# A decoder trunk on eight cores: how the last pass adds its gated embedding and stores its output

## The edit

In the last pass only: SyncE stores the residual X (two chunks a transfer) once the MLP's result has been added to it (`store_base`). VectorE no longer runs `mul` and `add_ple` there; `scale_ple` multiplies a chunk by its gain and by 1/sqrt in one operation, in place, in float32. GpSimd's queue then issues eight transfers a tile that add the chunk to the output in memory (`accum_op=ALU.add`, float32), each after its chunk is scaled and after the tile's residual is stored. TensorE computes tile B's last four projections after its last four gates instead of between them, and ScalarE runs gates 6 and 7 together, loads the table for Ln and squares chunks 4 to 7 after that. The kernel ends when the accumulating transfers have landed.

```diff
--- before.py
+++ after.py
@@ -297,6 +297,7 @@
         s_cst, s_xh, s_w0 = sem("cst"), sem("xh"), sem("w0first")
         s_x0 = [[sem("x0%s%d" % (n, d)) for d in range(4)] for n in "AB"]
         s_x1, s_out = [sem("x1A"), sem("x1B")], [sem("outA"), sem("outB")]
+        s_base, s_acc = [sem("baseA"), sem("baseB")], [sem("accA"), sem("accB")]
         s_early = [[sem("early%s%d" % (n, h)) for h in range(2)] for n in "AB"]
         s_p = [Sig(sem("pA"), 1, 16), Sig(sem("pB"), 1, 16)]
         s_ws, s_bs, s_bv = (Sig(sem(n), 1, 16) for n in ("ws", "bs", "bv"))
@@ -328,7 +329,7 @@
         dSum, dT4, dT3 = sig("dSum", PARTS_PER), sig("dT4", [0, 4, 4, 4]), sig("dT3", [0, 4, 4, 4])
         dT1, dT7, dT6 = (sig(n, [0, 4, 4, 4]) for n in ("dT1", "dT7", "dT6"))
         dW = sig("dW", [0, 32, 32, 32])
-        dM, dR, dE, dEp = pair("dM", 12), pair("dR", 16), pair("dE", 8), pair("dEp", 3)
+        dM, dR, dE, dEp = pair("dM", [12, 12, 12, 8]), pair("dR", 16), pair("dE", 8), pair("dEp", 3)
         dInit, dVb = sig("dInit", [3, 0, 0, 0]), pair("dVb", 8, v_halo)
         dWs, dMask, dFold = sig("dWs", [3, 3, 0, 0]), sig("dMask", [8, 8, 0, 0]), sig("dFold", [16, 16, 0, 0])
         dHh, dNmr, dGh = sig("dHh", [9, 0, 0, 0]), sig("dNmr", 1), sig("dGh", [16, 0, 0, 0])
@@ -577,6 +578,12 @@
                     for oc in range(8):
                         if oc == 2:
                             sums(A, p + 1, PRE)
+                        proj(oc)
+                elif s == B:
+                    for oc in range(4):
+                        proj(oc)
+                    rows("G", mG, s, p, 4, block(p, GATE1), xb, ready, ends, g.cbs)
+                    for oc in range(4, 8):
                         proj(oc)
                 else:
                     for oc in range(4):
@@ -1128,11 +1135,9 @@
                     squares(B, p, PLE, 2)
                     gate(B, p, 5)
                     squares(B, p, PLE, 3)
-                    gate(B, p, 6)
-                    squares(B, p, PLE, 4)
-                    gate(B, p, 7)
-                    squares(B, p, PLE, 5, 6, 7)
+                    gate(B, p, 6, 7)
                     ln_table()
+                    squares(B, p, PLE, 4, 5, 6, 7)
                 rsqrt(B, p, PLE)
 
         def vector_program(e):
@@ -1398,6 +1403,16 @@
                 xv = T.X[:, d0:d0 + 2, a - T.xoff: b - T.xoff]
                 e.tensor_tensor(out=xv, in0=xv, in1=T.f(O_UNITS[j], d0, a, b, 2), op=ALU.add).then_inc(
                     dR[s].hit(p, (0 if j == MIX else 4) + d0 // 2), 1)
+
+            def scale_ple(s, p, *every):
+
+                g, T = SPAN[p][s], S[s]
+                q.wait_ge(*aRs[s](p, 7))
+                for dc in every:
+                    q.wait_ge(*dE[s](p, dc))
+                    y = T.f(PLE_O, dc, *g.r)
+                    e.scalar_tensor_tensor(out=y, in0=y, scalar=cv(g.l, V_POSTPLE, dc), in1=T.rb(*g.r), op0=ALU.mult,
+                                           op1=ALU.mult).then_inc(dR[s].hit(p, 8 + dc), 1)
 
             def add_ple(s, p, *every):
                 g, T = SPAN[p][s], S[s]
@@ -1760,9 +1775,9 @@
                 gated(A, p, 6, 7)
                 mul(B, p, FFO, 6)
                 add(B, p, FFO, 6)
-                mul(A, p, PLE, 0)
-                mul(A, p, PLE, 2)
                 if p + 1 < NPASS:
+                    mul(A, p, PLE, 0)
+                    mul(A, p, PLE, 2)
                     add_ple(A, p, 0, 1, 2, 3)
                     mul(A, p, PLE, 4)
                     mul(A, p, PLE, 6)
@@ -1772,20 +1787,11 @@
                     gated(B, p, 4, 5, 6, 7)
                     h_norm(A, p + 1, 4, 5, 6, 7)
                 else:
-                    add_ple(A, p, 0, 1)
-                    gated(B, p, 0, 1)
-                    mul(A, p, PLE, 4)
-                    gated(B, p, 2)
-                    mul(A, p, PLE, 6)
-                    gated(B, p, 3)
-                    add_ple(A, p, 2, 3)
-                    gated(B, p, 4)
-                    add_ple(A, p, 4, 5)
-                    gated(B, p, 5, 6, 7)
-                    add_ple(A, p, 6, 7)
-            for d0 in (0, 2, 4, 6):
-                mul(B, NPASS - 1, PLE, d0)
-            add_ple(B, NPASS - 1, *range(8))
+                    scale_ple(A, p, 0, 1, 2, 3)
+                    gated(B, p, 0, 1, 2, 3)
+                    scale_ple(A, p, 4, 5, 6, 7)
+                    gated(B, p, 4, 5, 6, 7)
+            scale_ple(B, NPASS - 1, *range(8))
 
         def gpsimd_program(e):
             q = Waiter(e)
@@ -1840,6 +1846,15 @@
                 if j in PARTS_AT[p]:
                     load_part(p, PARTS_AT[p][j])
 
+            p = NPASS - 1
+            for s in (A, B):
+                t = SPAN[p][s].t
+                q.wait_ge(s_base[s], 16 * 4)
+                for dc in range(8):
+                    q.wait_ge(*dR[s](p, 8 + dc))
+                    e.dma_start(out=outT[:, dc, t * TT:(t + 1) * TT], in_=S[s].f(PLE_O, dc, OWN0, COLS),
+                                accum_op=ALU.add).then_inc(s_acc[s], 16)
+
         def sync_program(e):
             q = Waiter(e)
 
@@ -1871,6 +1886,14 @@
                 for dc in range(8):
                     q.wait_ge(*dR[s](p, 8 + dc))
                     e.dma_start(out=outT[:, dc, t * TT:(t + 1) * TT], in_=S[s].x(dc, OWN0, COLS)).then_inc(s_out[s], 16)
+
+            def store_base(s, p):
+
+                t = SPAN[p][s].t
+                for d in range(4):
+                    q.wait_ge(*dR[s](p, 4 + d))
+                    e.dma_start(out=outT[:, 2 * d:2 * d + 2, t * TT:(t + 1) * TT],
+                                in_=S[s].X[:, 2 * d:2 * d + 2, OWN0 - S[s].xoff:COLS - S[s].xoff]).then_inc(s_base[s], 16)
 
             def x_next(s, t):
                 T = S[s]
@@ -1917,15 +1940,16 @@
                     sgu_load(p + 1)
                 if last and more:
                     x_early(B, SPAN[p + 1][B].t)
-                if last:
+                if last and more:
                     store(A, p)
-                    if more:
-                        x_next(A, SPAN[p + 1][A].t)
+                    x_next(A, SPAN[p + 1][A].t)
                     store(B, p)
-                    if more:
-                        x_next(B, SPAN[p + 1][B].t)
+                    x_next(B, SPAN[p + 1][B].t)
+                elif last:
+                    store_base(A, p)
+                    store_base(B, p)
             for s in (A, B):
-                q.wait_ge(s_out[s], 16 * 16)
+                q.wait_ge(s_acc[s], 16 * 8)
 
         with nc.Block() as block:
             @block.tensor
```

## What the kernel has to compute

```python
for i in range(2):                                     # x: (4, 4096, 1024) float32
    ...                                                # token mixing, x = x + rmsnorm(merged @ w_o)
    h = rmsnorm(x, pre_ffn_g[i])
    f = jnp.square(jax.nn.relu(h @ w_ff1[i])) @ w_ff2[i]
    x = x + rmsnorm(f, post_ffn_g[i])                  # "the residual" below
    gate = jax.nn.sigmoid(x @ w_ple_gate[i])           # 1024 x 1024
    e = p[i] @ w_ple_proj[i]                           # 256 x 1024
    x = x + rmsnorm(gate * e, post_ple_g[i])           # the gated embedding (PLE)
```

## Baseline

| what | value |
|---|---|
| median of 3 runs (lowest, highest) | 2014.0 us (2012.46, 2219.81) |
| the profiled execution's own time | 2014.07 us |
| its span, slowest of 8 cores (all: 2007.2 to 2012.5) | 2012.5 us |
| TensorE busy in the span | 1964.3 us, 98% |
| VectorE, ScalarE, GpSimd busy | 1276.0, 854.3, 101.9 us |
| granted TensorE clock, every core | 0.997 of full speed |
| last matmul begins, last VectorE operation ends | 1997.15, 2009.85 us |

### Its profile

One profiled execution on the slowest core, in us unless ns is written; L12 is line 12 of the kernel. 1 busy time (PEld: TensorE's weight loads), 2 busy tenths in 40 slices (PEclk: granted clock), 3 DMA queues, 4 the chain that ended last, 5 costly groups with the idle time before them and its releaser, 6 DMA issues.

```text
span 2012.5 us, 30518 instructions; the slowest of 8 cores (2007.2 to 2012.5 us)
## 1 busy us (share of the span) xinstructions
PE 1964.3 (98%) x10376; PEld 1000.7 (50%) x10376; DVE 1276.0 (63%) x2015; ACT 854.3 (42%) x1377; POOL 101.9 (5%) x189
## 2 busy tenths in 40 slices
PE   6999999999999999999999999999999999999996
PEld 4566666666555444444444444444444444444443
DVE  2668585423785867756586576845587575663658
ACT  4463064311756405532285621733167550553226
POOL 0000000000000000000000000000000000000000
PEclk9999999999999999999999999999999999999998
DMA  8537836777454576575688357454544343443562
GB/s 196 98 64 143 169 66 121 146 160 130 95 102 74 113 147 126 105 172 150 147 213 199 64 132 131 84 122 125 147 101 83 67 102 69 79 74 80 151 136 84
DMA packets 54885, 239.75 MB, mean 119 GB/s; under 512 B 4304, under 2 KB 7504, under 8 KB 34128
## 3 DMA queue, kind: packets, MB, share of 16 engines
q0 software_dynamic: 29200, 183.52, 48.5%
q1 hardware_dynamic: 24992, 53.20, 7.9%
q10 hardware_dynamic: 544, 1.08, 0.2%
HBM read 350.51 MB, written 35.13 MB: 192 GB/s over the span
## 4 chain that ended last, share of the span: by engine, by line
PE 89%; DVE 3%; DMA 3%; issue 2%; ACT 2%; DVEq 0%; ACTq 0%; POOL 0%; POOLq 0%; SPq 0%
PE PS L412 55%; PE PS L455 14%; PE PS L429 10%; PE PS L519 6%; PE PS L472 1%; DMA WB<-wst 1%; DMA PARTS<-wpc 1%; PE PS L562 1%; DVE S L1210 1%; PE PS L548 1%; PE PS L530 1%; DMA XA<-xT 0%; DVE XB L1407 0%; ACT U1B L767 0%; DMA XB<-xT 0%
## 5 line engine op out<-in xcount | busy, mean ns | idle before, releaser
L412 PE MATMUL PS<-U0A,WB 128*128 128x512 bf16 (+2 forms) x2304 | 402.1, 333 | 2.5 <-ACT U56A L848 1.7
L412 PE MATMUL PS<-U0B,WB 128*128 128x512 bf16 x1792 | 395.6, 379 | 0.0
L412 PEld LDWEIGHTS PS<-U0A,WB 128*128 128x128 bf16 x2304 | 223.8, 98 | 166.5 <-issue 3.9
L412 PEld LDWEIGHTS PS<-U0B,WB 128*128 128x128 bf16 x1792 | 174.0, 98 | 203.5
L893 ACT ACTIVATE TMP<-PS 128x512 f32<-128x512 f32 (+1 forms) x256 | 150.7, 598 | 238.9 <-PE PS L412 211.4
L767 ACT ACTIVATE U1A<-PS 128x512 f32<-128x512 f32 (+1 forms) x40 | 22.9, 601 | 272.5 <-PE PS L429 212.3
L1839 POOL DMA_DIRECT2D WB<-wst x113 | 59.8, 530 | 1424.1 <-PE PS L412 820.8
L1210 DVE TENSOR_TENSOR S<-S 128x525 f32<-128x525 f32 (+5 forms) x96 | 67.7, 705 | 10.4 <-DVE S L1210 0.5
L412 PE MATMUL PS<-U3A,WB 128*128 128x264 bf16 (+1 forms) x448 | 72.9, 320 | 0.0
L412 PE MATMUL PS<-U3B,WB 128*128 128x512 bf16 x320 | 72.3, 379 | 0.0
L429 PE MATMUL PS<-U0A,WB 128*128 128x512 bf16 (+1 forms) x320 | 60.8, 348 | 5.2 <-DVE U0A L1147 3.7
(11 more groups left out here) (275 smaller groups left out, 3175.7 us busy)
## 6 DMA issues: line engine op xcount, KB each, us to landing
WB<-wst POOLq DMA_DIRECT2D x119, 1024.0 KB, 9.4
WB<-wsum POOLq DMA_DIRECT2D x30, 1024.0 KB, 5.1
wsum<-SG SPq DMA_DIRECT2D x16, 1280.0 KB, 8.4
PARTS<-wpc POOLq DMA_DIRECT2D x16, 1024.0 KB, 14.7
WB<-wst POOLq DMA_DIRECT2D x8, 512.0 KB, 5.2
wfold<-WB SPq DMA_DIRECT2D x4, 1024.0 KB, 5.2
outT<-XA SPq DMA_DIRECT2D x16, 256.0 KB, 6.7
outT<-XB SPq DMA_DIRECT2D x16, 256.0 KB, 6.0
```

Source lines behind the costliest of these rows:

```text
L412: m = e.matmul(PS[:, bk, 0:w], WB[:, b, k * kstride + fi * 128: k * kstride + (fi + 1) * 128], rhs(k, c0, c0 + w), start=(k == 0), stop=(k ...
```

## Expected

TensorE was taken to bound the kernel up to the last projection, then a serial tail. First chunk at 2000.2, eight accumulations about 10.5 us and some 2.5 us give about 2013; forecast 2014.5 us, range 2008.5 to 2021 us.

## Measured

Run time stayed within half a per cent, up by 0.35%.

| | before | after |
|---|---|---|
| median of 8 runs each | 2013.28 us | 2020.1 us |
| ratio of after to before, 95% interval | | 1.0035 [1.0023, 1.0047] |
| profiled execution, its span | 2014.07, 2012.5 us | 2020.09, 2018.5 us |
| TensorE, VectorE, GpSimd busy | 1964.3, 1276.0, 101.9 us | 1964.0, 1266.7, 116.0 us |

The kernel became slower by 7 us, a third of a per cent. The medians leave nothing out; the ratio is taken over undisturbed runs.

The account below looks back on a forecast made before the run.

Parts of the forecast that it names:

- TensorE's work doesn't change and nothing can be won ahead of the last projection: Up to the last projection: TensorE bounds the kernel with unchanged work, so the change acts only in the last 55 us.
- The new order of gates, projections, table load and squares gives about 0.4 us: Ahead of the last normalisation: the 1.28 us table load runs before four squares of about 0.56 us, gaining about 0.4 us.
- VectorE ends about 4.5 us earlier: Last normalisation: one pass of 5.5 us replaces 4.6 us of products and 5.4 us of adds; VectorE ends 4.5 us earlier.
- The transfers take the gain back, as they read more: Output transfers at the end: they also read their destination and get slower, giving back VectorE's 4.5 us; no change in time.
- Eight accumulations take 1.1 to 1.4 us each, about 10.5 us: Tile B's output from 2000.2 us: each 256 KB accumulation takes 1.1 to 1.4 us, eight about 10.5 us.
- Some 2.5 us to begin and to land: Tile B's last transfers: some 2.5 us to begin and land, on top of the eight accumulations' time.
- The way to slower: Output transfers: 4 us per accumulation, tile A's eight delay tile B's, sixteen from 1983 end at 2047; 2049 us, slower chance 0.03.
- the 2000.2 of the prediction: Start of tile B's output: the first chunk is ready at about 2000.2 us instead of 2005.3.

## Review

### Why the prediction held within its range and was too low by 5.6 us

The prediction said 2014.5 us, no change, in a range from 2008.5 to 2021; measured were 2020.1 us against 2013.28. The range held by 0.9 us, and no term of the prediction's sum led to its upper end, so that it held is partly luck. The main cause of the 7 us loss is the accumulating transfers of tile B, the last work of the kernel. With the addition left out and all else kept, the time fell from 2020.1 to 2010.8 us. The new order of TensorE's and ScalarE's work, put alone into the kernel before, left it at 2013.15 us against 2013.09.

The tail, from the end of the last Exp (ScalarE's last step of tile B's 1/sqrt, for which VectorE waits) to the end of the span on the slowest core, goes from before to after in these steps. In the upper four kernels it is the same on all eight cores within 0.2 us. In the changed kernel it is 19.1 to 20.2 us, so that the last step is 2.3 to 3.4.

| kernel | median us | tail us | step |
|---|---|---|---|
| before | 2013.28 | 12.7 | |
| one VectorE pass, plain writes from SyncE (residual not added) | 2009.38 | 8.7 | -4.0 |
| the same writes from GpSimd's queue | 2010.8 | 11.1 | +2.4 |
| the same with the addition, into SBUF (the sum not stored) | 2016.74 | 16.8 | +5.7 |
| the change: with the addition, into HBM | 2020.1 | 20.2 | +3.4 |

- **TensorE's work doesn't change and nothing can be won ahead of the last projection.** Right: 1964.3 us busy before, 1964.0 after.
- **The new order of gates, projections, table load and squares gives about 0.4 us.** It gave 0.1 us between the two traces. The two terms named, 1.28 us saved against three squares of 0.56, do not make a gain of 0.4 either. The table load of 1.28 us did leave the path. But all four of tile B's last products of gate and projection now wait for the projections behind the gates (VectorE idle for 3.5 us ahead of them). The four squares follow at 0.54 us each, and the last one's sum delays Ln by 0.6 us.
- **VectorE ends about 4.5 us earlier.** Right. Its work from the end of Exp to its last operation fell from 10.0 to 5.6 us, and 4.0 us of it came through where plain stores from SyncE followed.
- **The transfers take the gain back, as they read more.** That they take it back was right. The reason, the bytes read, fits but is not shown by itself. In the kernel before, a weight transfer from a float32 source took 9.4 us and one from a bfloat16 source 5.1 us for the same 1024 KB written. But the first also converts, and an accumulation also adds, and no run parts the second read from that work on the data.
- **Eight accumulations take 1.1 to 1.4 us each, about 10.5 us.** This is the step that failed. From those two rows the second read of 256 KB is worth 1.1 us. That had to be added to what a plain store of 256 KB takes, 0.7 us at the 380 GB/s of before; the sum is 1.8 us a transfer. The prediction spoke of the same again for the source, but its 1.1 to 1.4 us hold little more than one read. Measured were 14.5 us of busy engines for eight, 1.8 us each, and 15.3 us from the first packet (2001.15) to the end of the last (2016.4), since a few engines finished late. That 1.8 comes out exactly is partly chance: it takes in the slow packets of HBM, which no term foresaw, and with the same additions made in SBUF it was 12.5 us busy, 1.6 each.
- **Some 2.5 us to begin and to land.** It was 4.0: from the first scaled chunk (1999.19) to the first packet 1.96 us, and from the end of the last packet to the end of the span 2.0 us, against 0.7 us with SyncE's stores before. Of the latter 1.4 us are the longer wait at the program's end that every kernel had which ended on transfers of GpSimd's queue.
- **The way to slower: 4 us for each accumulation, and tile A's eight still queue when tile B's come.** It was 1.8 us each, and they didn't. They landed at about 1997.2 us, 2.5 us before the first of B was issued.

The terms that were too small, 15.3 against 10.5 us and 4.0 against 2.5, add up to 6.3 us. The first scaled chunk was ready 1.0 us before the 2000.2 of the prediction. What is left, 5.3 us, is the distance of the span, 2018.5 us, from the 2013.2 to which the prediction's sum comes.

The Trainium skill explains such a factor on its page "Collectives: The Full Stack" (section "The bandwidth ceiling: the fold count and why AG ≠ RS ≠ AR"): the reduce step of a ring of cores is half as fast as the copy because the add needs two source reads, both on one ring of descriptors, and not because adding costs time. The runs here agree in the factor, on a local transfer: 170 to 200 GB/s against 380, in SBUF as in HBM. Whether the reads are the reason here they don't show. The skill's page "DMA: Bandwidth & Descriptors" (section "Latency and other measured facts") puts the first byte at about 0.6 us on the hardware path and about 1 us on the software path, and HBM at 0.2 us on average and 2 us under load. For the first, a plain write's first packet came 0.8 us after its issue by SyncE and 1.1 us after that by GpSimd (1.4 with the addition). For the second, single packets of 1.4 us and more in HBM, and of 0.34 us at most in SBUF, point the same way. That load on HBM makes them was not tested.

Open is why a few engines finish late in HBM. The slow packets are there on all eight cores: 65 to 91 of the 1024 of tile B took over 0.35 us, and none into SBUF. Either a larger share of them falls on some engines by chance, or another core of the same HBM disturbs them. No run tells these apart.

### What to carry to other kernels

An addition moved into a transfer makes the transfer dearer: here it kept the transfer engines busy 2.2 times as long as the plain store into SBUF, and 2.6 times into HBM. Count the extra read on top of the plain price, not in its place, and compare the sum with what the compute engine saves. Here VectorE's shorter work took 4.0 us off the tail, and the additions and their queue put 11.5 on it. It did not pay where the transfers are the last thing the kernel does. It may where other work covers them, as tile A's eight ran for 14 us under tile B's computation, but no run here tests that by itself. For the last transfers also look at which queue they leave from: that of GpSimd began 0.7 us later and made the program's end longer by 1.4 us.

### What the runs showed of the hardware

- A packet of 2 KB of an accumulating transfer took 178 ns at the median into HBM and 191 into SBUF, a plain store's 84 ns (from the records of single packets). One hundredth of those into HBM took over 1.4 us on the slowest core, and the longest 2.7 us.
- GpSimd's queue wrote plain rows of 2 KB in packets of 4 KB (641 packets for 2.11 MB), but accumulated in packets of 2 KB (1153).
- GpSimd issued an accumulating transfer every 0.66 us, as fast as VectorE made chunks (0.68 us), so that issuing them wasn't what held them up.
- With transfers of GpSimd's queue as the last work, SyncE's wait for the other engines at the program's end was 1.6 us instead of 0.2, with the addition and without it.
